# Fifteen extra products in the preparation of each next head of a forgetting attention

## The diff under test

In the forgetting attention, and only where the number of the next head is a loop variable (six of the eight heads: the first head's preparation, and that of the last head, are as before), TensorE makes 8 products at the start of the preparation's step 1 and 7 at the start of step 3. Each multiplies a 128x128 identity with 256 columns in bfloat16, writes columns 0 to 255 of `rough`, and waits for nothing. The rough scores made later overwrite the result.

```diff
 SPIN_FIRST, SPIN_STEP = 30, 8
+SPIN_AT = {1: 8, 3: 7}
 DOUBLES = 4
...
                 def preparation(n, b, step):
+                    if stacked and step in SPIN_AT and not isinstance(n, int):
+                        for m in range(SPIN_AT[step]):
+                            pe.matmul(rough[:, 0:2 * P], ident_bf[:, :], spin_cols, start=True, stop=True)
                     for r in PREP_AT.get(step, ()):
                         st, _, _ = prep_parts(b, r)
```

## The program it belongs to

```python
def _attend(q, k, v, q_pos, k_pos, per_frame, lq=None, lk=None):
    ...
        s = jnp.einsum('bqhd,bkhd->bhqk', qi, k, preferred_element_type=jnp.float32) * scale
        ...
            mask = k_pos[None, :] <= pi[:, None]
        ...
            s = s + (li - lk_t)
        s = jnp.where(mask[None, None], s, -jnp.inf)
        p = jax.nn.softmax(s, axis=-1)
        return jnp.einsum('bhqk,bkhd->bqhd', p.astype(v.dtype), v)
...
    lk = jnp.cumsum(logf_all, axis=1)
    lq = lk[:, Tk - T:]
    o_fox = _attend(f_q, fk_all, fv_all, q_pos, k_pos, True, lq, lk)
```

## Baseline

| | before |
|---|---|
| median of 3 timed runs | 2792.02 us (2788.04 to 2803.13) |
| the profiled execution's own time | 2774.5 us |
| span of the profiled execution | 2772.7 us |
| mean granted TensorE clock in it | 0.968 |
| PE busy | 2598.4 us (94%) |
| DVE / ACT / POOL busy | 922.9 / 675.6 / 460.1 us |

### Its profile

The page is one execution under the profiler, slowest core; times in us unless marked ns, Lnnn a source line. Parts: engine busy times, 40 slices in busy tenths (PEclk is TensorE's granted clock), DMA queues, the critical chain, the costliest instruction groups (busy, mean ns, idle before and its releaser), DMA issues. The chain is left out here.

```text
span 2772.7 us, 36782 instructions
## 1 busy us (share of the span) xinstructions
PE 2598.4 (94%) x14647; PEld 2325.3 (84%) x14647; DVE 922.9 (33%) x1609; ACT 675.6 (24%) x1170; POOL 460.1 (17%) x274
## 2 busy tenths in 40 slices
PE   5999999999996999789979789898999999999997
PEld 5999999999995789678855577776999999999996
DVE  4222222222227222455433354444222222222225
ACT  4111111111115101434413244423111111111112
POOL 1111111111113000001000021222111111111113
PEclk9999999999998999899989898998999999999999
DMA  4111111011105220110034400123211011111104
GB/s 156 46 46 46 45 45 36 28 42 45 45 0 182 103 72 29 42 45 0 0 135 163 149 1 0 32 90 122 61 46 36 27 43 45 45 45 31 44 16 144
DMA packets 134649, 161.66 MB, mean 58 GB/s; under 512 B 9648, under 2 KB 105008, under 8 KB 132528
## 3 DMA queue, kind: packets, MB, share of 16 engines
q1 hardware_dynamic: 134576, 160.66, 18.0%
HBM read 138.04 MB, written 22.60 MB: 58 GB/s over the span
## 5 line engine op out<-in xcount | busy, mean ns | idle before, releaser
L65 PE MATMUL ffn_gate_ps<-all_xT_hi,ffn_gu_hi 128*128 128x384 f32 x1056 | 356.3, 337 | 20.0 <-DVE all_xT_lo L163 11.8
L378 DVE TENSOR_TENSOR ffn_prod<-ffn_up_ps,ffn_silu 128x384 f32<-128x384 f32 x132 | 73.6, 558 | 893.6 <-ACT ffn_silu L346 893.6
L346 ACT ACTIVATE ffn_silu<-ffn_gate_ps 128x384 f32<-128x384 f32 x132 | 64.9, 492 | 1222.6 <-PE ffn_up_ps L67 1222.6
L66 PE MATMUL ffn_gate_ps<-all_xT_lo,ffn_gu_hi 128*128 128x384 f32 x1056 | 355.6, 337 | 0.0
L67 PE MATMUL ffn_gate_ps<-all_xT_hi,ffn_gu_lo 128*128 128x384 f32 x1056 | 355.4, 337 | 0.0
L65 PE MATMUL ffn_up_ps<-all_xT_hi,ffn_gu_hi 128*128 128x384 f32 x1056 | 352.9, 334 | 0.0
L67 PE MATMUL ffn_up_ps<-all_xT_hi,ffn_gu_lo 128*128 128x384 f32 x1056 | 352.7, 334 | 0.0
L66 PE MATMUL ffn_up_ps<-all_xT_lo,ffn_gu_hi 128*128 128x384 f32 x1056 | 352.7, 334 | 0.0
L65 PE MATMUL ffn_down_ps<-ffn_dn_hi,ffn_a_hi 128*128 128x512 f32 x792 | 309.2, 390 | 2.2 <-DVE all_acc L391 2.1
L391 DVE TENSOR_TENSOR all_acc<-ffn_down_ps,all_acc 128x512 f32<-128x512 f32 x360 | 246.0, 690 | 195.2 <-PE ffn_down_ps L67 195.2
L67 PE MATMUL ffn_down_ps<-ffn_dn_hi,ffn_a_lo 128*128 128x512 f32 x792 | 308.6, 390 | 0.0
(11 more groups left out here) (359 smaller groups left out, 3892.2 us busy)
## 6 DMA issues: line engine op xcount, KB each, us to landing
gu_raw<-in_w_ffn_gu SPq DMA_DIRECT2D x88, 512.0 KB, 5.1
ffn_dn_raw<-in_w_ffn_down SPq DMA_DIRECT2D x22, 1024.0 KB, 5.0
h<-all_acc SPq DMA_DIRECT2D x18, 512.0 KB, 2.9
dec_high_fk<-in_cache_fox_k SPq DMA_DIRECT2D x8, 1024.0 KB, 5.2
dec_x_fv<-in_cache_fox_v SPq DMA_DIRECT2D x8, 1024.0 KB, 4.7
out_fox<-inp_stage SPq DMA_DIRECT2D x27, 256.0 KB, 2.0
in_raw<-in_w_in SPq DMA_DIRECT2D x6, 1024.0 KB, 7.6
fox_x_rows<-out_fox SPq DMA_DIRECT2D x3, 2048.0 KB, 14.4
```

Of the source, the lines that this page charges most:

```text
L65: pe.matmul(out, w_hi, x_hi, start=first, stop=False)
L66: pe.matmul(out, w_hi, x_lo, start=False, stop=False)
L346: act.activation(silu[:, u % 2, :], gate_ps[:, u % 2, 0:GN], ACT.Silu).then_inc(silu_ok, 1)
L378: dve.tensor_tensor(prod[:, u % 2, :], up_ps[:, u % 2, 0:GN], silu[:, u % 2, :], ALU.mult).then_inc(prod_ok, 1)
```

## Measured

New time over old: 0.990, so faster.

| | before | after |
|---|---|---|
| median of 6 runs each | 2790.03 us (2775.35 to 2803.13) | 2763.10 us (2761.28 to 2763.74) |
| ratio, 95% interval | | 0.990 (0.9869 to 0.9932) |
| the profiled execution's own time | 2774.5 us | 2761.28 us |
| span of the profiled execution | 2772.7 us | 2759.5 us |
| mean granted TensorE clock in it | 0.968 | 0.974 |

The kernel became 27 us faster by the medians, and its times now lie within 2.5 us of each other where they lay 28 us apart.

A forecast was written before the change was run, and what follows sets the result against it. The prediction took TensorE as the bound where the change acts, idle 1.15 and 0.91 us a head waiting for VectorE. One clock drop, 11 us, less 1 us added work, perhaps further drops: 2792 less 12 gives 2780 us (2765 to 2797).

The forecast's parts named there:

- The products cost next to nothing, 0 to 2 us.: In steps 1 and 3 of six heads, spins fit TensorE's idle time; added work 0 to 0.3 us a head.
- The gain can only be the clock, and one drop costs 11.1 us.: Forgetting heads: after step 3's idle 0.91 us the clock fell to 0.50 for most of a head, costing 11.1 us.
- "I take 12 us" of gain, 2780 us (2765 to 2797).: Whole kernel: one drop, 11 us, less 1 us added work, perhaps further drops; 2792 less 12 gives 2780 us.
- The gain comes because the gaps are filled.: Forgetting heads: filling idle 1.15 us (step 1) and 0.91 us (step 3) keeps the clock at 1.00, as in latent heads.
- The clock's drop comes all the same, or moves elsewhere.: Strongest opposing case: all 90 spins push at 0.13 us, drop stays or moves to a later stage; 2804 us.

## Looking back

### Why the prediction was right in kind and wrong in size

The main cause of the 27 us: in the kernel before TensorE's granted clock falls from 2.4 to 1.2 GHz in some of the forgetting heads and stays there for about a head. The fall comes right behind the first rough score of step 3, and each such drop costs 11 to 12 us (a head of 32.59 us in place of 21.47 us). The products right ahead of that score keep the clock up. With the seven of step 3 alone the kernel took 2764 to 2768 us in all four executions, with the eight of step 1 alone 2763 to 2814 us in ten, as before the change. None of the 34 executions with products in step 3 (all fifteen, these seven in either place, or three) has the time of a drop, against 51 of 64 before. That the products do it by the work they add, and not by the idle time they fill, is likely but not fully shown.

- *The products cost next to nothing, 0 to 2 us.* Right. A head takes 21.48 us with them and took 21.47 us without: TensorE waited for VectorE there anyway. Where it doesn't, they cost: all fifteen in the last step, 11, made a head 1.6 us longer, 9.5 us over six heads.
- *The gain can only be the clock, and one drop costs 11.1 us.* Right. In the profiled executions before and after the change the forgetting heads took 160.54 and 149.42 us, and the windows that had 0.50 have 1.00. In two further traces a drop cost 12.3 us and, on average over three, 12.1 us.
- *"I take 12 us" of gain, 2780 us (2765 to 2797).* This is the term that failed. The prediction counted the one drop of the profiled execution, 11 us less 1 us of added work. It saw that the timed runs lie 14 to 29 us higher, perhaps by further drops, and gave these only the 2 us that are left of the 12. The measured gain was 27 us: 11 us for the one drop and about 16 us for the further ones, 2.2 to 2.4 drops of 12.1 to 11.1 us in all. The profiled execution of before had one drop and was the fastest seen by then. The spread of the timed runs was the evidence at hand: 2788, 2792 and 2803 us lie 13.5, 17.5 and 28.6 us above 2774.5 us, so one to three further drops, and after the change nothing of it is left (2761.28 to 2763.74 us). Had the whole of the spread been taken as drops in these heads, the sum was 2792 less 17.5 less 11.1, or 2763 us, outside the range that was given.
- *The gain comes because the gaps are filled.* Half right. All five falls in the traces come 0.7 to 1.1 us behind the gap of step 3, but filling it isn't needed. With seven products put behind the wait for VectorE, both idle times stayed (1.14 and 0.91 us) and all 12 executions took 2766 to 2771 us, the time without a drop. The eight of step 1, which fill the longer gap, did nothing that is seen. This speaks for the added work right ahead of the first rough score. But with the seven behind the wait a head was also 0.65 us longer, and no run shows whether this change of rhythm alone would keep the clock.
- *The clock's drop comes all the same, or moves elsewhere.* Neither came: the clock stayed at 1.00 through all the heads of the trace after, and from the last head's start to the end of the span the two executions differ by 0.3 us.

The Trainium skill, "TensorE: Matmul & The Clock Gate", section "What's actually happening", says that a monitor sets the clock to half or full by how busy TensorE has been recently. The two levels, 0.50 and 1.00, are those of this trace. In section "A second HAM failure mode: psum-queue depth-cycling" the same page of the Trainium skill tells of a kernel whose short idle times between groups of products make the clock go back and forth. The kernel before does so, with idle times of 1.15 and 0.91 us; the run with products behind the wait shows that the idle times may stay when more work stands beside them, and in the trace of before the clock fell in one of six heads that all have them, so the idle times alone don't explain it.

The same page of the Trainium skill says in "Part 4: PE-mode transpose" that transposes don't count as busy in the way that products do. No run here takes it apart, but it would fit that the last transposes of step 1 end some 4 us ahead of the fall.

What stays open: why the eight products of step 1, some 5 us ahead of the first rough score, don't help where three do right ahead of it; how few would do; and why it happens in some heads and executions and not in others. In all three traces with a drop the first one comes in the fourth of the six heads, which no run explains. A kernel with three products behind the wait, one with fewer than three, and one whose heads are 0.65 us longer without products in step 3 weren't tried.

### What to carry to other kernels

When timed runs of one kernel spread by steps and the mean granted clock goes with them, multiply the cost of a clock drop by the number of drops in a typical execution, not by the number in the one that was profiled. A handful of cheap products on a bfloat16 identity, at the place behind which the clock falls, can keep it up, and where TensorE waits anyway they are free. Judge such a change by many executions: one profile of the kernel with its products in the wrong place showed no drop, while eight of ten executions had some.

### What the runs showed of the hardware

- The granted clock can fall to 0.50 behind a stretch in which TensorE is idle for no more than 1.15 us at a time: before the fall of the trace of before it stood idle for 1.15 and 0.91 us in a head of 21.47 us.
- A drop lasted about one head, 24 us in the trace of before (from about 1683.5 to 1707.4 us) and 27 us in four others, with TensorE busy nearly all the time.
- Three 128x256 bfloat16 products in each of six heads, 0.50 us of busy time in the profile, decided whether 11 to 12 us were lost again and again: by their times 51 of 64 executions of the kernel before had at least one drop, none of the 12 with three products in step 3.
